# First modulation summed on VectorE by shift and scale pairs, row-wise mean square, rotary steps between chunks

## What was changed

The first modulation's matrix is brought in eight loads, one for each feature tile, each holding one shift and one scale tile of 128 features by 1024. VectorE multiplies each by silu(c) and sums it into one column, adds the bias and forms the factor, tile by tile. ScalarE squares x in its row layout and sums each token's row as it goes, takes the inverse root, and scales the rows; TensorE transposes both the raw x and the scaled rows. ScalarE forms h and its high part from the transposed scaled rows in PSUM with scale and bias columns. The loads are ordered anew: c and x come early, weight pieces between the pairs, the small rotary inputs last. GpSimd subtracts the low parts of weight pieces 0 and 2, VectorE that of piece 1. The 21 steps of the rotary tables are put one to a slot in the first feed-forward stage, and their sines at its end. The modulation's remaining loads start after the seventh pair is used. At the end of the kernel the transposes go feature tile by feature tile and the output is stored in four parts, not two.

```diff
         @block.sync
         def _(sp):
             sp.dma_start(rows_in, a["rows"]).then_inc(in_loaded, 16)
-            for n in range(2):
-                if plan.subs:
-                    sp.dma_start(first_w[:, n, :], a["first"][n]).then_inc(first_loaded[n], 16)
+            sp.dma_start(c_rows[:, :], a["c"].partition_broadcast(P)).then_inc(c_rows_loaded, 16)
+
+            def first(kt):
+                if kt >= FIRST_SLOTS:
+                    sp.wait_ge(first_used, 2 * (kt - FIRST_SLOTS) + 2)
+                sp.dma_start(first_w[:, kt % FIRST_SLOTS, :, :], a["first"][kt]).then_inc(first_loaded[kt], 16)
+
+            def weights(n):
+                sp.dma_start(w_raw[:, n, :], a["ws"][n]).then_inc(raw_loaded[n], 16)
+
+            first(0)
+            sp.dma_start(x_in, a["x"].rearrange("(b p) d -> p b d", p=P)).then_inc(x_loaded, 16)
+            weights(0)
+            first(1)
+            weights(1)
+            for kt in range(2, KT - 1):
+                first(kt)
+            weights(2)
+            first(KT - 1)
             sp.dma_start(inv_freq[:, :], a["inv_freq"]).then_inc(small_loaded, 16)
             sp.dma_start(pos_i[:, :], a["positions"].partition_broadcast(P)).then_inc(small_loaded, 16)
             sp.dma_start(sinks[:, :], a["sinks"].partition_broadcast(P)).then_inc(small_loaded, 16)
             sp.dma_start(lam_w[:, :, :, :].rearrange("p a b c -> p (a b c)"),
                          a["lambda"].partition_broadcast(P)).then_inc(small_loaded, 16)
-            for n in range(2, FIRST_SLOTS):
-                if plan.subs:
-                    sp.dma_start(first_w[:, n, :], a["first"][n]).then_inc(first_loaded[n], 16)
-                if n == 3:
-                    sp.dma_start(x_in, a["x"].rearrange("(b p) d -> p b d", p=P)).then_inc(x_loaded, 16)
-            if plan.subs:
-                sp.dma_start(c_rows[:, :], a["c"].partition_broadcast(P)).then_inc(c_rows_loaded, 16)
-                for n in range(FIRST_SLOTS, 8):
-
-                    sp.wait_ge(first_used, n - FIRST_SLOTS + 1)
-                    m = n % FIRST_SLOTS
-                    sp.dma_start(first_w[:, m, :], a["first"][n]).then_inc(first_loaded[m], 16)
-            for n in range(RING):
-                sp.dma_start(w_raw[:, n, :], a["ws"][n]).then_inc(raw_loaded[n], 16)
             with sp.Fori(1, NP // RING) as r:
                 for s in range(RING):
 
@@ -519,11 +521,12 @@
             for n in range(NP // RING * RING, NP):
                 sp.wait_ge(lo_ready, n - RING + 1)
                 sp.dma_start(w_raw[:, n % RING, :], a["ws"][n]).then_inc(raw_loaded[n % RING], 16)
-            for b in range(TB):
-
-                sp.wait_ge(out_ready, 2 * b + 2)
-                sp.dma_start(out[b * P:(b + 1) * P, :], out_sb[:, b, :]).then_inc(stored, 16)
-            sp.wait_ge(stored, 16 * TB)
+            for half in range(2):
+                for b in range(TB):
+                    c = slice(half * 512, half * 512 + 512)
+                    sp.wait_ge(out_ready, 2 * half + b + 1)
+                    sp.dma_start(out[b * P:(b + 1) * P, c], out_sb[:, b, c]).then_inc(stored, 16)
+            sp.wait_ge(stored, 16 * 2 * TB)
...
+            for n in (0, 2):
+                pool.wait_ge(hi_ready, n + 1)
+                if n:
+                    pool.wait_ge(lo_ready, n)
+                pool.tensor_tensor(w_lo[:, n, :], w_raw[:, n, :], w_hi[:, n, :].bitcast(F32),
+                                   ALU.subtract).then_inc(lo_ready, 1)
             if plan.subs:
-                pool.wait_ge(c_ready, 1)
+                pool.wait_ge(first_used, 2 * KT - 2)
...
+                if st["key"] == ("hyb", 0):
+                    act.wait_ge(rope_chain, ROPE_STEPS)
+                    act.activation(lam_s[:, 0:4], lam_s[:, 0:4], ACT.Exp).then_inc(lam_ready, 1)
+
+            def opening():
+
+                silus()
+                act.wait_ge(c_rows_loaded, 16)
+                act.activation(c_rows[:, :], c_rows[:, :], ACT.Silu).then_inc(c_rows_ready, 1)
+                logs_and_exps()
+                act.wait_ge(const_ready, 3)
+                act.wait_ge(x_loaded, 16)
+                for b in range(TB):
+                    link(act.activation(x_rows[:, b, :], x_in[:, b, :], ACT.Square, accum_out=r_tok[:, b:b + 1]))
+                chained()
+                link(act.activation(r_tok[:, :], r_tok[:, :], ACT.Ln, bias=eps_c[:, 0:1], scale=1.0 / D))
+                chained()
+                link(act.activation(r_tok[:, :], r_tok[:, :], ACT.Exp, scale=-0.5))
+                hi_ahead(0)
+                chained()
+                for b in range(TB):
+                    act.activation(x_rows[:, b, :], x_in[:, b, :], ACT.Copy, scale=r_tok[:, b:b + 1]).then_inc(x_scaled, 1)
+                hi_ahead(1)
+                for j in range(4):
+                    act.wait_ge(xin_T, j + 1)
+                    act.activation(xt_pair(j), PS[4 + j][:, :].rearrange("p (t n) -> p t n", t=2),
+                                   ACT.Copy).then_inc(xt_ready, 2)
+                for kt in range(KT):
+                    if kt == KT - 2:
+                        hi_ahead(2)
+                    act.wait_ge(xr_T, kt // 2 + 1)
+                    act.wait_ge(first_mod, kt + 1)
+                    shift, scale = mods[:, plan.subs[0], kt:kt + 1], mods[:, plan.subs[0], KT + kt:KT + kt + 1]
+                    act.activation(h_hi[:, kt, :], acc(kt), ACT.Identity, bias=shift, scale=scale).then_inc(hhi_ready, 1)
+                    act.wait_ge(xin_T, 4)
+                    act.activation(work[:, kt, :], acc(kt), ACT.Identity, bias=shift, scale=scale).then_inc(t_ready, 1)
...
+                if st is plan.steps[0]:
+                    act.wait_ge(rope_chain, ROPE_STEPS)
+                    for k, t in enumerate((sin_t, cos_t)):
+                        act.activation(t[:, :], rope_w[2 + 2 * k], ACT.Sin).then_inc(rope_ready, 1)
...
-            for q in range(4):
-                act.wait_ge(outT, q + 1)
-                act.activation(out_sb[:, q // 2, (q % 2) * 512:(q % 2 + 1) * 512], PS[4 + q][:, :],
-                               ACT.Copy).then_inc(out_ready, 1)
+            for half in range(2):
+                for b in range(TB):
+                    act.wait_ge(outT, 2 * half + b + 1)
+                    act.activation(out_sb[:, b, half * 512:half * 512 + 512], PS[4 + 2 * b + half][:, :],
+                                   ACT.Copy).then_inc(out_ready, 1)
...
+            def opening():
+
+                s = plan.subs[0]
+                m = mods[:, s, :]
+                added = [0] * KT
+
+                def total(kt, x):
+                    dve.wait_ge(first_loaded[kt], 16)
+                    w = first_w[:, kt % FIRST_SLOTS, x, :]
+                    c = kt + KT * x
+                    dve.tensor_tensor_reduce(out=w, in0=w, in1=c_rows[:, :], scale=1.0, scalar=0.0, op0=ALU.mult,
+                                             op1=ALU.add, accum_out=ada_sum[:, s, c:c + 1]).then_inc(first_used, 1)
+
+                def add_bias(kt):
+                    dve.wait_ge(first_used, 2 * kt + 2)
+                    pair = slice(kt, kt + KT + 1, KT)
+                    b = COL["ada_b"] + 24 * s + kt
+                    added[kt] = link(dve.tensor_tensor(m[:, pair], ada_sum[:, s, pair], cols[:, b:b + KT + 1:KT], ALU.add))
+
+                def factor(kt):
+                    chained(added[kt])
+                    g = COL["norm_g"] + 8 * s + kt
+                    dve.scalar_tensor_tensor(out=m[:, KT + kt:KT + kt + 1], in0=m[:, KT + kt:KT + kt + 1], scalar=1.0,
+                                             in1=cols[:, g:g + 1], op0=ALU.add, op1=ALU.mult).then_inc(first_mod, 1)
+
+                def lo(kt):
+                    dve.wait_ge(t_ready, kt + 1)
+                    dve.tensor_tensor(h_lo[:, kt, :], work[:, kt, :], h_hi[:, kt, :].bitcast(F32),
+                                      ALU.subtract).then_inc(hlo_ready, 1)
+
+                dve.wait_ge(c_rows_ready, 1)
+                for kt in range(KT):
+                    if kt == 5:
+                        dve.wait_ge(lo_ready, 1)
+                        lo_ahead(1)
+                        lo(0)
+                    total(kt, 0)
+                    if kt:
+                        factor(kt - 1)
+                    if kt > 5:
+                        lo(2 * kt - 10)
+                    total(kt, 1)
+                    if kt >= 5:
+                        lo(2 * kt - 9)
+                    add_bias(kt)
+                factor(KT - 1)
+                for kt in (6, 7):
+                    lo(kt)
...
+                if st is plan.steps[0]:
+                    dve.wait_ge(lo_ready, 3)
+                else:
+                    lo_ahead(n + 2)
                 lo_ahead(n + 3)
                 ada_open(st)
+                if st["key"] == ("ffn", 1):
+                    lambda_columns()
```

(64 more changed lines are left out.)

## The program it belongs to

```python
c_act = jax.nn.silu(c)
mod = (c_act @ ada_w[layer] + ada_b[layer]).reshape(bsz, N_SUB, 3, D_MODEL)[:, :, :, None, :]
def modulate(t, sub):
    return rms_norm(t, norm_g[layer, sub]) * (1.0 + mod[:, sub, 1]) + mod[:, sub, 0]
h = modulate(x, 0)
x = x + HALF_STEP * (1.0 + mod[:, 0, 2]) * swiglu(h, ffn_w_gate[layer, 0], ffn_w_up[layer, 0], ffn_w_down[layer, 0])
...
cos, sin = rope_tables(positions)
```

## Baseline

| | before |
|---|---|
| median of 3 executions | 2569.05 us (2562.27 to 2569.48) |
| the profiled execution's own time | 2566.13 us |
| its span | 2564.4 us |
| mean granted TensorE clock | 0.985 |
| TensorE matmul busy | 2464.9 us (96%) |
| VectorE busy | 1738.8 us (68%) |
| ScalarE busy | 1193.2 us (47%) |
| GpSimd busy | 90.3 us (4%) |
| HBM traffic | 183 GB/s over the span |

### Profiler output for the unedited kernel

The page is one execution under the profiler, slowest core; times in us unless marked ns, Lnnn a source line. Parts: engine busy times, 40 slices in busy tenths (PEclk is TensorE's granted clock), DMA queues, the critical chain, the costliest instruction groups (busy, mean ns, idle before and its releaser), DMA issues.

```text
span 2564.4 us, 46748 instructions
## 1 busy us (share of the span) xinstructions
PE 2464.9 (96%) x19423; PEld 2349.8 (92%) x19423; DVE 1738.8 (68%) x2212; ACT 1193.2 (47%) x1480; POOL 90.3 (4%) x166
## 2 busy tenths in 40 slices
PE   8999989999999998899999999999998999998998
PEld 5999978999999988899987999889997899987998
DVE  3777778777777766555677656767558665686655
ACT  3334764433433654343455434654345633555433
POOL 1110000010000000000000000110000000000000
PEclk9999999999999999999999999999999999999999
DMA  6887456688688441355443554334552255442552
GB/s 266 289 315 265 166 181 215 225 283 276 238 289 277 164 146 66 121 202 186 148 148 115 183 192 166 134 129 165 181 195 83 93 202 181 148 148 99 197 195 84
DMA packets 75129, 471.50 MB, mean 184 GB/s; under 512 B 8584, under 2 KB 8968, under 8 KB 26376
## 3 DMA queue, kind: packets, MB, share of 16 engines
q1 hardware_dynamic: 56000, 400.79, 43.4%
q0 software_dynamic: 18432, 67.12, 7.6%
q10 hardware_dynamic: 584, 2.00, 0.2%
HBM read 468.83 MB, written 1.05 MB: 183 GB/s over the span
## 4 chain that ended last, share of the span: by engine, by line
PE 82%; DVE 8%; ACT 6%; issue 3%; DMA 1%; SPq 0%; DVEq 0%; ACTq 0%
PE bank L2045 23%; PE bank L2047 22%; PE bank L2046 22%; ACT w_hi L606 2%; PE bank L2051 2%; PE bank L2056 2%; PE bank L2052 2%; DVE w_lo L1211 2%; ACT ARENA L849 1%; DVE ARENA L1610 1%; DVE ARENA L1607 1%; PE bank L2123 1%; PE bank L2660 1%; DMA work<-in_x 1%; DVE XT L1313 1%
## 5 line engine op out<-in xcount | busy, mean ns | idle before, releaser
L1211 DVE TENSOR_TENSOR w_lo<-w_raw,w_hi 128x2048 fp32r<-128x2048 f32 x371 | 850.1, 2293 | 383.1 <-ACT w_hi L606 381.9
L606 ACT ACTIVATE w_hi<-w_raw 128x2048 fp32r<-128x2048 f32 x371 | 707.8, 1911 | 552.8 <-PE bank L2047 542.9
L2045 PE MATMUL bank<-h_hi,w_hi 128*128 128x256 f32 x3376 | 953.1, 282 | 0.3 <-DVE w_lo L1211 0.3
L2046 PE MATMUL bank<-h_lo,w_hi 128*128 128x256 f32 x3376 | 942.6, 279 | 0.0
L2047 PE MATMUL bank<-h_hi,w_lo 128*128 128x256 f32 x3376 | 942.1, 279 | 0.0
L2045 PEld LDWEIGHTS bank<-h_hi,w_hi 128*128 128x128 f32 x3376 | 633.9, 188 | 7.9 <-issue 7.3
L2046 PEld LDWEIGHTS bank<-h_lo,w_hi 128*128 128x128 f32 x3376 | 632.8, 187 | 3.6 <-issue 3.4
L2047 PEld LDWEIGHTS bank<-h_hi,w_lo 128*128 128x128 f32 x3376 | 633.8, 188 | 0.0
L2045 PE MATMUL bank<-d_hi,w_hi 128*128 128x256 f32 x1920 | 545.8, 284 | 17.5 <-DVE d_lo L1510 9.0
L2046 PE MATMUL bank<-d_lo,w_hi 128*128 128x256 f32 x1920 | 540.6, 282 | 0.0
L2047 PE MATMUL bank<-d_hi,w_lo 128*128 128x256 f32 x1920 | 540.1, 281 | 0.0
(11 more groups left out here) (381 smaller groups left out, 2361.8 us busy)
## 6 DMA issues: line engine op xcount, KB each, us to landing
w_raw<-in_ws SPq DMA_DIRECT2D x371, 1024.0 KB, 4.8
ada_wbuf<-in_ada POOLq DMA_DIRECT2D x128, 512.0 KB, 5.0
ARENA<-in_first SPq DMA_DIRECT2D x8, 1024.0 KB, 16.0
work<-in_x SPq DMA_DIRECT2D x1, 1024.0 KB, 16.7
ARENA<-in_wax ACTq DMA_DIRECT2D x1, 1024.0 KB, 4.8
out_y<-ARENA SPq DMA_DIRECT2D x2, 512.0 KB, 2.6
ARENA<-in_wg ACTq DMA_DIRECT2D x1, 768.0 KB
c_rows<-in_c SPq DMA_DIRECT2D x1, 512.0 KB, 24.5
```

What stands on the lines that cost most here:

```text
L606: act.activation(w_hi[:, slot, :], w_raw[:, slot, :], ACT.Copy).then_inc(hi_ready, 1)
L1211: dve.tensor_tensor(w_lo[:, s, :], w_raw[:, s, :], w_hi[:, s, :].bitcast(F32), ALU.subtract).then_inc(lo_ready, 1)
L2045: pe.matmul(o, whi, xhi, start=start, stop=False, skip_group_check=True)
L2046: pe.matmul(o, whi, xlo, start=False, stop=False, skip_group_check=True)
```

## Measured

The kernel now needs 1.0% less time.

| | before | after |
|---|---|---|
| median of 4 executions | 2568.67 us (2562.27 to 2569.48) | 2539.44 us (2538.11 to 2547.67) |
| ratio, 95% interval | | 0.9895 (0.988 to 0.9909) |
| profiled execution's own time | 2566.13 us | 2538.91 us |
| its span | 2564.4 us | 2537.1 us |
| mean granted TensorE clock | 0.985 | 0.983 |

The kernel became about 1.05% faster, 27 us by the ratio.

What follows compares the result with a forecast made beforehand. TensorE, 96% busy, was taken to bound the kernel except in the opening. About 21 us from the opening and 1.5 us at the end made 22.5 us less: 2547 us, range 2538 to 2557.

Steps and rivals of the forecast that it cites:

- the opening's gain: Opening: the first projection, unable to end before 66 us in the old kernel, ends near 45; gain about 21 us.
- the whole modulation chain: Opening: TensorE's modulation multiplies until 41.2 us, turning sums to columns and summing squares, which put the first projection at 54.80 us.
- the loads stay ahead: Opening: about 13.4 MB of loads, last shift-and-scale pair near 36.5 us; sixteen sums, 19.5 us, take less and are mostly hidden.
- the likely case: Opening: VectorE ends near 43 us, last column tile near 45; 2547 us in all, chance 0.89 of over 0.3% faster.
- its bad one: Sums queue behind last load, GpSimd subtraction slows VectorE, projection ends near 70 us, rotary steps show; about 2579 us, slower 0.03.
- TensorE's lower clock: Opening: TensorE does the earlier column tiles of the first projection perhaps at the lower clock, charged 1 us.
- Rotary steps in the first feed-forward stage: First feed-forward stage: 21 steps of about 0.35 us fit in VectorE's slack, busy 31.89 of 40 us.
- The end: Kernel's end: four transposes remain of ten behind the last update and the last store is halved, about 1.5 us less.

## Looking back

### Why the prediction was right, and where its parts were off

The prediction was 2547 us with a range of 2538 to 2557; 2539.44 us was measured. The direction and the source of the opening's gain were right. That the size came out within 8 us is in part luck: two misses offset each other, one in the opening and one that it did not see. Without the second the kernel takes 2554 us.

**The main cause.** The larger part of the gain is the opening: with the two matmul constants put back to their old addresses and all else of the change kept, the kernel took 0.9935 (0.9919 to 0.9952) and 0.9938 (0.9921 to 0.9955) of the time before in two such kernels, 16 to 17 us less. In the traces the first projection (the two weight pieces with which the first feed-forward stage opens) ended at 50.71 us instead of 67.68, 17.0 us earlier, and the end of the kernel took 1.4 us less; 4.8 us were lost between. (Between the profiled executions the two kernels are 14 and 12 us ahead, not 16 to 17, as that of the kernel before, at 2566.13 us, was one of its faster ones.) The rest of the change's 0.9895, some 0.4% or 11 us, goes with a side effect: the two new small tiles move the identity and the tile of ones by 32 bytes, and with them moved some of the last feed-forward stages start a matmul every 0.113 us and not every 0.117. Of the last four feed-forward stages, 12 of 28 in seven profiles did so with these two tiles moved, and none of 16 in four profiles with them at their old addresses.

**The opening's gain, predicted 21 us: 17.0.** The prediction took the whole modulation chain off TensorE and moved the end of the projection from 66 us, the earliest possible before, to near 45 us, behind VectorE, which it let end near 43 us. Measured, it moved from 67.68 to 50.71. That VectorE sets the end and that the loads stay ahead was right: VectorE was busy 9.90 and 9.96 of 10 us from 20 to 40. The step that failed is GpSimd's subtraction, which the prediction left at no price in the likely case and named only in its bad one. Two modulation sums on VectorE that started beside one took 5.35 and 5.60 us instead of 1.22, 8.5 us in all. With no subtraction on GpSimd both took 1.22 us and the projection ended at 45.69 us. The Trainium skill, page "SBUF — State Buffer", section "Who interferes with whom", states that a VectorE instruction with two SBUF inputs and a GpSimd instruction that reads SBUF exclude each other, the later one waiting out the earlier. The traces agree: both instructions have two SBUF inputs, and the sum that starts 0.27 us after the start of a 4.54 us subtraction lasts 5.35 us. In the changed kernel with the old addresses a 0.42 us low part of h, which reads two tiles as well, took 4.81 us beside one.

**TensorE's lower clock, 1 us charged.** The granted clock was 0.84 and 0.56 of full in the stretches 20 to 30 and 30 to 40 us, and 1.00 from 40 to 50, while VectorE was the one waited for. At half of the clock TensorE started a matmul every 0.213 us and not every 0.117, but at 44.3 us it had caught up and waited 3.06 us for VectorE, which was held by GpSimd, so in the changed kernel the lower clock cost nothing that shows. With GpSimd's subtractions gone TensorE had no gap from 31.57 us to the end at 45.69 us, while VectorE's last low part was done at 42.55; there the lower clock cost 2 to 3 us, an estimate from some 28 matmuls started 0.213 us apart, and the charge of 1 us was too small.

**Rotary steps in the first feed-forward stage, predicted free.** Nearly so: TensorE started 341 matmuls in 40 us there against 342, and over the stage the lead fell from 17.0 to 16.4 us. By 2046 us, though, 4.8 of the 17.0 us had gone. The next feed-forward stage, in which VectorE now computes the attention's lambda columns, took 196.6 us against 195.2; in the eight profiles with the new opening it took 196.1 to 197.0, in the three with the old one 195.2 to 195.4. That the lambda columns are the reason was not tested. An attention stage took 118.0 us against 115.4. It took 117.8 us too in the old kernel with nothing but the addresses moved, so there it is not the opening; but it took 117.9 in the new kernel at the old addresses as well, and why stays open.

**The end, predicted 1.5 us: 1.4.** From the last update to the end of the span 6.1 us became 4.7, and in the kernel before with that part alone it is 4.7 too.

**What the prediction did not have: the matmul interval.** It took every later stage as unchanged. In the profiled executions the last two feed-forward stages were 6.6 us shorter each (170.5 against 177.1 us). It is no fixed gain: a second profile of the same kernel had one such stage, and the median of that second set was 2548.93 us. With TensorE's program brought back to its old length it stayed (three such stages, 0.9913); with the two constants back at their old addresses it was gone in both kernels that had them there; and the old kernel at the new addresses ran at 0.9922 (0.9902 to 0.9942) with no computation changed. How the address of two constants, which TensorE reads only at the borders of these stages, brings it about is not shown. Nor is which of the two it is, and the one profile of the old kernel at the new addresses fell on an execution without a short stage.

### What to carry to other kernels

Work given to an idle GpSimd is not free when VectorE is the engine waited for: price it as its own length on VectorE if both read two tiles of SBUF, here 4.1 to 4.4 us for a subtraction that VectorE does in 2.29. When a change adds or drops a tile, later tiles can move; before a gain far from the edit is credited to the edit, time the old kernel with the new addresses and the new one with the old. And compare the time of a distant, untouched stage in the two traces before summing: a total that agrees with the forecast can hide two misses.

### What the hardware did that was not expected

With TensorE full and the granted clock at 1.00, the same stream of 128x128 by 128x256 matmuls ran at one of two intervals, 0.113 or 0.117 us, and in the last four feed-forward stages kept it from the stage's start to its end: 170.5 or 177.1 us for a stage. Which of the two a stage got varied between executions of one kernel (2532.11 to 2549.32 us). In the last feed-forward stages the shorter one was seen only with the identity and the ones away from addresses 140096 and 140608, by 32 or by 64 bytes (12 stages of 28, against none of 16). It is no property of these addresses alone: the kernel before has it too, in its second stage, where 179 matmuls fell into 20 us.

The Trainium skill, page "TensorE: Matmul & The Clock Gate", section "Wait — 56ns, not 53.3ns?", gives the start-to-start interval of back-to-back matmuls at the higher clock as the columns over 2.4 GHz and about 2.5 ns, an estimate of 0.109 us for 256 columns; both intervals measured here, in a stream with a weight load for each matmul, are longer.
